# Weight units of a decoder trunk stored as two halves with 4 KB rows instead of one block with 8 KB rows

## The edit

In DRAM each unit was a block of 128 rows of 8 KB. It becomes a block of 256 rows of 4 KB: first the 128 left halves of the rows, then the 128 right halves. The load of a whole unit writes the same bytes to the same places of a partition, as two pieces of 4 KB from places 512 KB apart. The loads of quarters still have rows of 2 KB, which now lie 4 KB apart and not 8 KB.

```diff
+ROW = 1024
...
-                        sp.dma_start(ring(u, raw=True)[:, cols], stream[u][:, cols])\
+                        half = stream[u][t // 2 * P:(t // 2 + 1) * P, t % 2 * WIDE:(t % 2 + 1) * WIDE]
+                        sp.dma_start(ring(u, raw=True)[:, cols], half)\
                             .then_inc(q_landed[QUARTERED.index(u) % QUARTER_SEMS][t], 16)
                 else:
-                    sp.dma_start(ring(u, raw=True), stream[u]).then_inc(w_landed[slot], 16)
+                    sp.dma_start(ring(u, raw=True).rearrange("p (a n) -> p a n", n=ROW),
+                                 stream[u].rearrange("(a p) n -> p a n", p=P)).then_inc(w_landed[slot], 16)
...
-    return np.stack([unit(step) for step in PLAN])
+    def by_rows(w):
+
+        return w.reshape(P, UNIT // ROW, ROW).transpose(1, 0, 2).reshape(-1, ROW)
+
+    return np.stack([by_rows(unit(step)) for step in PLAN])
```

## What the kernel has to compute

```python
def reference(x, mem, norm_mix, w_in, sinks, gain_a, gain_b, gain_c, w_out,
              norm_xattn, norm_mem, wq_x, wk_x, wv_x, wo_x,
              norm_ffn, w_gate, w_up, w_down, norm_final):
    h = x
    for l in range(DEPTH):
        a = rmsnorm(h, norm_mix[l])
        h = h + hybrid_mixer(a, w_in[l], sinks[l], gain_a[l], gain_b[l], gain_c[l], w_out[l])
        mem_n = rmsnorm(mem, norm_mem[l])
        h = h + memory_cross_attn(rmsnorm(h, norm_xattn[l]), mem_n, wq_x[l], wk_x[l], wv_x[l], wo_x[l])
        h = h + swiglu(rmsnorm(h, norm_ffn[l]), w_gate[l], w_up[l], w_down[l])
    return rmsnorm(h, norm_final)

def swiglu(h, w_gate, w_up, w_down):
    return (jax.nn.silu(h @ w_gate) * (h @ w_up)) @ w_down
```

## Baseline

| | value |
|---|---|
| time, median of 3 executions | 825.37 us (825.09 to 828.96) |
| span of the profiled execution | 815.3 us on the slowest core, 808.4 on the fastest |
| TensorE busy | 746.3 us (92%) |
| VectorE busy | 578.0 us (71%) |
| ScalarE busy | 510.9 us (63%) |
| loaded and stored | 233.52 MB in 41145 packets, mean 286 GB/s |
| load of a whole unit into the ring, issue to landing | 18.5 us, median of 88 |

### Its profile

The page is one execution under the profiler, slowest core; times in us unless marked ns, Lnnn a source line. Parts: engine busy times, 40 slices in busy tenths (PEclk is TensorE's granted clock), DMA queues, the critical chain, the costliest instruction groups (busy, mean ns, idle before and its releaser), DMA issues.

```text
span 815.3 us, 9038 instructions; the slowest of 8 cores (808.4 to 815.3 us)
## 1 busy us (share of the span) xinstructions
PE 746.3 (92%) x3550; PEld 567.8 (70%) x3550; DVE 578.0 (71%) x586; ACT 510.9 (63%) x522; POOL 11.6 (1%) x27
## 2 busy tenths in 40 slices
PE   4998999999999999999989899999999978788886
PEld 3786788889998997768866656666666645555553
DVE  3653665655665366887568769889889877687876
ACT  4575654534453444875468768778778766676676
POOL 0000000000000000000000000000000000000000
PEclk9999999999999999999999999999999999999988
DMA  8999974544663446999999999999999999999993
GB/s 233 305 333 308 314 276 172 186 159 152 240 226 104 144 186 230 332 348 341 352 325 340 351 341 330 340 341 347 331 334 348 346 342 325 344 346 346 311 307 119
DMA packets 41145, 233.52 MB, mean 286 GB/s; under 512 B 5200, under 2 KB 5584, under 8 KB 15504
## 3 DMA queue, kind: packets, MB, share of 16 engines
q1 hardware_dynamic: 39616, 227.44, 82.6%
q0 software_dynamic: 1488, 5.51, 2.1%
HBM read 232.41 MB, written 0.52 MB: 286 GB/s over the span
## 4 chain that ended last, share of the span: by engine, by line
PE 56%; DMA 20%; DVE 15%; ACT 4%; SPq 4%; issue 1%; ACTq 0%; DVEq 0%
PE ps L1097 13%; PE ps L1099 13%; PE ps L1098 13%; DMA a_lo_raw<-stream 9%; DMA w_ring_raw<-stream 5%; PE ps L1103 5%; DVE w_ring L787 4%; PE ps L1104 4%; DMA work_raw<-stream 4%; ACT w_hi L529 4%; PE ps L1116 3%; SPq L457 3%; DVE a_lo L787 3%; DVE a_hi L787 3%; DVE values_b L787 2%; DMA a_hi_raw<-stream 2%
## 5 line engine op out<-in xcount | busy, mean ns | idle before, releaser
L1103 PE MATMUL ps<-w_hi,own 128*128 128x512 f32 x492 | 203.5, 414 | 36.5 <-DVE w_ring L787 11.0
L787 DVE TENSOR_TENSOR w_ring<-w_ring_raw,w_hi 128x2048 fp32r<-128x2048 f32 x84 | 191.2, 2289 | 60.6 <-ACT w_hi L529 60.6
L529 ACT ACTIVATE w_hi<-w_ring_raw 128x2048 fp32r<-128x2048 f32 x84 | 159.5, 1910 | 45.1 <-DMA w_ring_raw<-stream 26.3
L1103 PEld LDWEIGHTS ps<-w_hi,own 128*128 128x128 f32 x492 | 92.9, 189 | 89.5 <-issue 18.9
L1097 PE MATMUL ps<-a_hi,w_hi 128*128 128x384 f32 (+2 forms) x288 | 96.7, 336 | 0.1
L1098 PE MATMUL ps<-a_lo,w_hi 128*128 128x384 f32 (+2 forms) x288 | 95.1, 330 | 0.0
L1097 PE MATMUL ps<-w_hi,a_hi 128*128 128x512 f32 x192 | 77.6, 404 | 10.9 <-DVE w_ring L776 10.9
L1104 PE MATMUL ps<-w_ring,own 128*128 128x512 f32 x216 | 85.2, 394 | 0.0
L787 DVE TENSOR_TENSOR a_lo<-a_lo_raw,w_hi 128x2048 fp32r<-128x2048 f32 x32 | 72.7, 2288 | 10.0 <-ACT w_hi L529 10.0
L1097 PE MATMUL ps<-w_hi,work 128*64 128x512 f32 x176 | 70.7, 402 | 6.0 <-DVE w_ring L787 3.0
L1099 PE MATMUL ps<-w_hi,a_lo 128*128 128x512 f32 x192 | 75.9, 395 | 0.0
(11 more groups left out here) (213 smaller groups left out, 1129.3 us busy)
## 6 DMA issues: line engine op xcount, KB each, us to landing
w_ring_raw<-stream SPq DMA_DIRECT2D x88, 1024.0 KB, 18.5
a_hi_raw<-stream SPq DMA_DIRECT2D x32, 1024.0 KB, 22.6
a_lo_raw<-stream SPq DMA_DIRECT2D x32, 1024.0 KB, 23.4
values_b_raw<-stream SPq DMA_DIRECT2D x23, 1024.0 KB, 16.7
work_raw<-stream SPq DMA_DIRECT2D x14, 1024.0 KB, 14.6
w_ring_raw<-stream SPq DMA_DIRECT2D x32, 256.0 KB, 17.8
a_hi_raw<-stream SPq DMA_DIRECT2D x16, 256.0 KB, 12.2
a_lo_raw<-stream SPq DMA_DIRECT2D x16, 256.0 KB, 12.5
```

The source lines that it names most:

```text
L529: nc.scalar.activation(hi_part(u), ring(u, raw=True), ACT.Copy).then_inc(w_hi_done, 1)
L787: nc.vector.tensor_tensor(ring(u), ring(u, raw=True), hi_part(u).bitcast(F32), ALU.subtract)\
L1103: mm(out, stationary, hi_part(u)[:, cols], start=start, stop=False)
```

## Forecast, written ahead of the run

The prediction took loads to bound the kernel from about 340 to 770 us. With no change of rate and 3 us won by finer sharing between the engines, 825 - 3 = 822 us, range 808 to 839.

## Timing with the edit

Run time went up by 0.67%.

The kernel with halves takes 830.49 us, the kernel before 825.23 us in the same runs: ratio 1.0067, with a 95% interval of 1.0048 to 1.0085. It is slower by 5 us. The forecast was 822 us, 3 us faster, so the time moved the other way, although it stayed inside the range of 808 to 839 us. Disturbed runs are left out of the ratios.

A forecast was written before the change was run, and what follows sets the result against it.

The forecast's parts named there:

- the bound stretch: From about 340 to 770 us, 430 us: bound by loads, DMA engines busy 0.99 to 1.00 at 335 to 342 GB/s.
- 1% of rate: Over the 430 us bound by loads, one per cent of rate was worth 4.3 us at the end.
- the strongest way to the other side: While loads bind: 20 ns for each row beside its bytes adds 5.4%, 23 us, giving 848 us; slower had chance 0.28.
- a shared supply: While loads bind: the rate stays the same whatever the rows are; no change of rate was the likeliest case.
- finer sharing between the engines: While loads bind: smaller rows share work more finely between the DMA engines and win 3 us.
- rows of 4 KB spread the reads better: Fast-side rival while loads bind: rate rises from 341 to 345 GB/s, saving 5 us, 820 us; faster had chance 0.36.
- about 702 GB/s for two cores together with 4 KB rows: Skill figure cited for the fast side, 351 GB/s each; by an estimate from it 12 us would go.

## Afterwards

### Why the prediction was wrong

**The cause of the measured outcome.** Each whole unit takes twice as many rows, and a row costs the DMA engines about 9 ns beside its bytes while they are the bottleneck. The traces show it packet by packet: the median packet took 84 ns with 2 KB, 159 with 4 KB and 309 with 8 KB, which is 75 ns for each 2 KB and 9 ns for each packet. The times agree. With the whole units alone changed the kernel took 837.6 us against 826.5, 11.1 us more; with four rows of 2 KB, 859.0 us, 32.5 us more. In the 430 us of the bound stretch one core moves 341 GB/s x 430 us = 147 MB, which is 1,118 rows of 8 KB for each of 16 engines, so 11.1 us are 9.9 ns for one row more, and 32.5 us are 9.7 ns for each of three. The kernel with both pieces of a row 256 bytes apart lost 7.8 us, 7.0 ns a row, so the times alone give 7 to 10 ns.

**What was right.** The prediction put the bound between 340 and 770 us on loads, and valued 1% of rate at 4.3 us of the end. The full change cost almost nothing ahead of that stretch (TensorE reached the same products at 411.0 us before and 411.3 after, in the mean of the cores), and each kernel with more rows had a lower rate in it. By that price a fall from 337 to 330 GB/s, 2.1%, is 9 us; those are the profiled rates with the quarters alone changed and with the full change, and the two ratios to the kernel before, 0.9949 and 1.0067, lie 9.8 us apart (these two kernels were not timed side by side). The prediction also named the mechanism that came true, a cost of each row beside its bytes, but gave it only the place of the strongest way to the other side.

**The step that failed.** The prediction read the even rate of 342, 340 and 335 GB/s with all engines busy as a shared supply that gives the same whatever the rows are. An even rate on a constant row size says nothing about another row size. Up to 764 us all weights in those stretches came in rows of 8 KB, so an even rate fits a shared supply and a cost per row alike. The one piece of evidence with another row size, the quarters at the end, pointed to a cost per row. The runs showed 337 to 341, 330 and 314 GB/s for 8, 4 and 2 KB, with the engines busy 1.00 of the time in each. The 3 us that finer sharing between the engines was to win had no row behind them, and no run showed a gain from smaller rows of whole units.

**The size of the slower case.** It was put at 20 ns for each row and 848 us, twice what was measured. The 20 ns came from one core and 24 us, 297 GB/s for quarters against 345 for whole units. The eight cores of the same stretch range from 293 to 333 GB/s with a mean of 309, which is 106 ns a row of 2 KB and, against 380 ns for 8 KB, by the same straight line 15 ns a row: nearer, from rows that were there. Nearer still were the packets themselves. In the trace of the kernel before, the median packet of 2 KB took 84 ns and that of 8 KB 309 ns, 9 ns a row by a straight line; with 1,118 rows that is an estimate of 10 us, or 835 us, for the whole units.

**What was given back.** The prediction gave no term to the new layout of the quarters. Alone it made the kernel 0.51% faster (0.32 to 0.71%), 823.3 us. That is why the full change lost 5 us and not 11. Quarters landed at 317 in place of 309 GB/s near the end, which accounts for about 1 us. Where the other 2 us come from stays open. A possible place is the first 60 us, where the quarters' rows took 107 ns in place of 127. With the whole units alone changed those rows took 129 ns, and TensorE reached the products near 411 us 3.6 us later than after the full change, which differs from that kernel in the quarters alone.

**The rivals.** That rows of 4 KB spread the reads better and raise the rate is refuted: it fell on every core. The Trainium skill, "DMA: Bandwidth & Descriptors", in its table of load streams beside iDMA reads, gives about 702 GB/s for two cores together with 4 KB rows, 351 each; here each core had 330 with such rows, under the profiler, and the measurement decides. That the jump of 512 KB costs is not the main cause: with the two pieces 256 bytes apart the kernel still lost 0.91% (0.68 to 1.14%) at 328 GB/s. The jump of 512 KB was 3.3 us slower, but the intervals overlap and the quarters lay differently in the two kernels too, so a price of the jump is neither shown nor excluded within those 3.3 us.

**The size of a transfer.** The Trainium skill, "Perfetto Trace Analysis", section "DMA Optimizations", says that larger transfers use the bandwidth of DRAM better and names going from 2 KB to 4 or 8 KB as an example. Every whole unit here is one load of 1 MB, so this bears on the change only if it is read for the rows of a load. Read so, the change goes the wrong way, and these runs agree: 859.0, 837.6 and 826.5 us for 2, 4 and 8 KB.

### What to carry to other kernels

Where the DMA engines are busy all the time, count the rows as well as the bytes. Price a row from the durations of single packets of two sizes in the same trace, or at least from the rates over all cores where rows of another size move, and multiply by the rows that one engine handles in the bound stretch. A steady rate does not say what sets it until the row size varies. Before two profiles are compared, set the span of each beside the usual time of its kernel; a profile can be of an execution that was shorter than usual. When an edit of the layout touches two kinds of load, time each part alone: here whole units lost 11 us and quarters won 3, and the winning part alone is a faster kernel.

### What the runs showed of the hardware

- The busy share of the DMA engines does not tell the row sizes apart: 1.00 at 341, 330 and 314 GB/s.
- A packet of a load has a fixed part. Most took 84, 159 or 309 ns for 2, 4 or 8 KB, that is 9 ns and 75 ns for each 2 KB. The mean of 8 KB, 383 to 387 ns, is above that for the packets that took longer (about a tenth took 590 ns or more).
- The quarters' rows of 2 KB are cheaper when they lie 4 KB apart in DRAM than 8 KB apart: 107 in place of 127 ns a row in the first 60 us, 0.51% of the whole kernel. With 8.5 KB between them a row took 116 ns there. What does that in the memory is not shown.
- Executions of one kernel differ by more than this change is worth. In every execution with its spans on record the time is 1.7 to 1.9 us above the longest span, whatever the size of the rows. The 815.3 us profiled for the kernel before therefore belong to an execution some 8 us shorter than the usual 825.4, and the two profiles show the change 12 us slower where the times show 5. Sizes are taken from the times, and from the profiles places, directions and the durations of packets.
- A link of the chain that waits for a landing was 32 to 39 us long with 8 KB rows, in two kernels, and 22 to 25 us with 4 KB, in three. The engines stayed busy in all of them, so this was taken as harmless; it was not tried by itself.
